# A four-layer hybrid block on one core: the opening by column quarters, and five small reorderings of norms, gates and splits

**Profiler page.** The page is one execution under the profiler, slowest core; times in us unless marked ns, Lnnn a source line. Parts: engine busy times, 40 slices in busy tenths (PEclk is TensorE's granted clock), DMA queues, the critical chain, the costliest instruction groups (busy, mean ns, idle before and its releaser), DMA issues.

```text
span 2578.5 us, 34360 instructions
## 1 busy us (share of the span) xinstructions
PE 2545.6 (99%) x12325; PEld 2058.6 (80%) x12325; DVE 1594.9 (62%) x2481; ACT 1170.3 (45%) x2123; POOL 325.6 (13%) x256
## 2 busy tenths in 40 slices
PE   8999999999999999999999999999999999999998
PEld 6887887788888887887877888888888777887777
DVE  5745767466777336637667457775345777647765
ACT  6433545434333225335353444333246555465463
POOL 1023301020111001225010101110010001110010
PEclk9999999999999999999999999999999999999999
DMA  5443342333333355442343333333323322332222
GB/s 124 102 86 63 83 93 69 63 98 90 98 98 96 98 106 83 93 82 62 90 82 68 77 93 98 98 98 93 99 79 105 82 66 60 85 93 75 81 60 73
DMA packets 416958, 221.93 MB, mean 86 GB/s; under 512 B 52768, under 2 KB 398912, under 8 KB 416576
## 3 DMA queue, kind: packets, MB, share of 16 engines
q1 hardware_dynamic: 416832, 220.26, 35.4%
HBM read 218.12 MB, written 2.10 MB: 85 GB/s over the span
## 4 chain that ended last, share of the span: by engine, by line
PE 92%; DMA 3%; DVE 2%; ACT 2%; issue 1%; POOL 0%; SPq 0%; ACTq 0%; DVEq 0%
PE pg L577 27%; PE pg L579 27%; PE pg L578 27%; PE pm L658 3%; DMA w_raw<-in_w_in_dram 2%; PE pm L2356 1%; PE pm L2237 1%; PE pm L2330 1%; PE pm L2192 1%; PE pm L2140 1%; ACT w_hi L567 1%; DVE w_lo L572 1%; PE pm L2370 1%; PE pm L2397 1%; PE pm L2143 0%
## 5 line engine op out<-in xcount | busy, mean ns | idle before, releaser
L572 DVE TENSOR_TENSOR w_lo<-w_raw,w_hi 128x1024 fp32r<-128x1024 f32 (+3 forms) x440 | 534.4, 1216 | 513.3 <-ACT w_hi L567 511.1
L577 PE MATMUL pg<-h_hi,w_hi 128*128 128x512 f32 x1856 | 738.3, 398 | 1.7 <-DVE conv_in L1776 0.8
L567 ACT ACTIVATE w_hi<-w_raw 128x1024 fp32r<-128x1024 f32 (+3 forms) x440 | 434.9, 989 | 654.3 <-DMA w_raw<-in_w_in_dram 291.5
L579 PE MATMUL pg<-h_hi,w_lo 128*128 128x512 f32 x1856 | 724.1, 390 | 0.0
L578 PE MATMUL pg<-h_lo,w_hi 128*128 128x512 f32 x1856 | 723.5, 390 | 0.0
L577 PEld LDWEIGHTS pg<-h_hi,w_hi 128*128 128x128 f32 x1856 | 349.2, 188 | 75.7 <-issue 5.8
L579 PEld LDWEIGHTS pg<-h_hi,w_lo 128*128 128x128 f32 x1856 | 348.7, 188 | 74.2
L578 PEld LDWEIGHTS pg<-h_lo,w_hi 128*128 128x128 f32 x1856 | 349.3, 188 | 68.8 <-issue 1.0
L577 PE MATMUL pg<-w_hi,h_hi 128*128 128x512 f32 (+2 forms) x448 | 169.2, 378 | 6.3 <-DVE w_lo L572 6.3
L579 PE MATMUL pg<-w_hi,h_lo 128*128 128x512 f32 (+2 forms) x448 | 166.9, 373 | 0.0
L578 PE MATMUL pg<-w_lo,h_hi 128*128 128x512 f32 (+2 forms) x448 | 166.8, 372 | 0.0
(11 more groups left out here) (397 smaller groups left out, 3762.9 us busy)
## 6 DMA issues: line engine op xcount, KB each, us to landing
w_raw<-in_w_in_dram SPq DMA_DIRECT2D x184, 512.0 KB, 5.1
w_raw<-in_ffn_w_up_dram SPq DMA_DIRECT2D x88, 512.0 KB, 3.8
w_raw<-in_w_out_dram SPq DMA_DIRECT2D x32, 512.0 KB, 3.9
w_raw<-in_ffn_w_down_dram SPq DMA_DIRECT2D x32, 512.0 KB, 3.9
w_raw<-in_w_branch_b_dram SPq DMA_DIRECT2D x16, 512.0 KB, 3.9
w_raw<-in_ffn_w_down_dram SPq DMA_DIRECT2D x16, 384.0 KB, 3.4
w_raw<-in_w_branch_a_dram SPq DMA_DIRECT2D x16, 256.0 KB, 2.8
w_raw<-in_w_branch_c_dram SPq DMA_DIRECT2D x16, 256.0 KB, 2.8
```

Of the source, the lines that this page charges most:

```text
L567: nc.scalar.activation(w_hi[:, s % HI, 0:n], w_raw[:, s % RAW, 0:n], ACT.Copy).then_inc(hi_done, 1)
L572: nc.vector.tensor_tensor(w_lo[:, s % RAW, 0:n], w_raw[:, s % RAW, 0:n], w_hi[:, s % HI, 0:n].bitcast(F32), ALU.subtract)\
L577: nc.tensor.matmul(dst, l_hi, r_hi, start=start, stop=False)
L579: return nc.tensor.matmul(dst, l_lo, r_hi, start=False, stop=stop)
```

**Timings so far.**

| | before |
|---|---|
| median of 3 runs | 2581.57 us (2581.38 to 2581.86) |
| profiled execution, its own time | 2580.18 us |
| its span | 2578.5 us |
| PE (TensorE matmuls) busy | 2545.6 us, 99% of the span |
| DVE (VectorE) busy | 1594.9 us, 62% |
| ACT (ScalarE) busy | 1170.3 us, 45% |
| mean granted clock of TensorE | 0.997 |
| chain that ended last | PE 92%, DMA 3%, DVE 2%, ACT 2% |

**Task.**

```python
# first block, twice
h = rmsnorm(x, attn_norm_g[layer]);  proj = h @ w_in[layer]
gm_u, gm_v, ssm_z, ssm_xbc, ssm_dt, da_q, da_k, da_v, gates = split_cols(proj, IN_SIZES)
y_a = chunked_spatial_gating(gelu(gm_u), gelu(gm_v), ...)
y_b = mamba2_mixer(ssm_z, ssm_xbc, ssm_dt, ...)
y_c = diff_attention(da_q, da_k, da_v, ...)
g = sigmoid(gates)
merged = g[0] * (y_a @ w_branch_a) + g[1] * (y_b @ w_branch_b) + g[2] * (y_c @ w_branch_c)
x = x + merged @ w_out
x = x + gated_ffn(rmsnorm(x, ffn_norm_g))
# second block, twice
proj = rms_norm(x, norm_g) @ w_in_2
y = concat(mla_mixer(...), short_conv_mixer(...), swa_mixer(...)) with their gates
x = x + y @ w_out_2
```

**Modification.** The change has five parts.

1. The input is loaded in four column quarters of 256 features for all 512 rows, each followed by one slab of the first weight. Each quarter is transposed, copied, multiplied by the gain and split by itself, the later three behind the first quarter of the slab before. Ahead of and behind the first quarter's transposes stand 8 and 28 transposes of the identity whose results nothing reads (`keep_busy`). The norm's factor of the first layer is spread later, before the last rows of the third slab.
2. Between the two layers of the second block the eight squares are added as a tree of four instructions, the first one earlier, and ahead of a low part that stood before them.
3. The matmuls that sum over features stream 32 copies of the column of ones instead of one; readers take every 32nd column of the bank.
4. The last gate of branch a is copied raw behind the first pair's exponentials and goes through its sigmoid after all pairs.
5. At the end of branch c one low part moves behind a reciprocal, another behind the last merge; the first product of branch b waits for its input tile by tile.

The diff, cut to its core:

```diff
-        def squares_added(dve, j):
-            for i in range(1, KD):
-                dve.wait_ge(S("sq_ready"), KD * (j - 1) + i + 1)
-                wait(dve, S("sq_added"), (KD - 1) * (j - 1) + i - 1)
-                nc.vector.tensor_tensor(sq_sum[:, :], sq_sum[:, :] if i > 1 else sq_apart[:, 0, :], sq_apart[:, i, :], ALU.add).then_inc(S("sq_added"), 1)
+        def squares_added(dve, j, part):
+            done = (KD - 1) * (j - 1)
+            if part == 0:
+                dve.wait_ge(S("sq_ready"), KD * (j - 1) + 4)
+                nc.vector.tensor_tensor(sq_apart[:, 0:2, :], sq_apart[:, 0:2, :], sq_apart[:, 2:4, :], ALU.add).then_inc(S("sq_added"), 1)
+            else:
+                dve.wait_ge(S("sq_ready"), KD * j)
+                nc.vector.tensor_tensor(sq_apart[:, 4:6, :], sq_apart[:, 4:6, :], sq_apart[:, 6:8, :], ALU.add).then_inc(S("sq_added"), 1)
+                dve.wait_ge(S("sq_added"), done + 2)
+                nc.vector.tensor_tensor(sq_apart[:, 0:2, :], sq_apart[:, 0:2, :], sq_apart[:, 4:6, :], ALU.add).then_inc(S("sq_added"), 1)
+                dve.wait_ge(S("sq_added"), done + 3)
+                nc.vector.tensor_tensor(sq_sum[:, :], sq_apart[:, 0, :], sq_apart[:, 1, :], ALU.add).then_inc(S("sq_added"), KD - 4)
+        def sums_of(bank, n):
+            return bank[:, 0:32 * n].rearrange("p (t c) -> p t c", c=32)[:, :, 0]
 
...
-                done = nc.tensor.matmul(bank[:, tt:tt + 1], sq_sum[:, tt * P:(tt + 1) * P], ones[:, 0:1], start=True, stop=True)
+                done = nc.tensor.matmul(bank[:, 32 * tt:32 * tt + 32], sq_sum[:, tt * P:(tt + 1) * P], ones[:, 0:1].broadcast_to([P, 32]), start=True, stop=True)
...
-                act.wait_ge(S(f"x_landed{j}"), 16)
+                for q in (0, 1):
+                    act.wait_ge(S(f"x_landed{2 * (j // TT) + q}"), 16)
...
+            act.wait_ge(setup, 1)
+            nc.scalar.activation(one_col[:, :], ones[:, :], ACT.Square)
             act.wait_ge(setup, 8)
+            def x_highs(q):
+                for i in (2 * q, 2 * q + 1):
+                    act.wait_ge(S("x_tp_left"), i + 1)
+                    x_high(act, 0, i)
+            pm_left(act, PM["sums1"])
+            x_highs(0)
+            split_hi(act, 0, 0, 0, WORDS[0])
             for j in range(TT):
                 x_square(j)
-            pm_left(act, PM["sums1"])
-            act.wait_ge(S("x_tp_left"), TT)
-            for i in range(4):
-                x_high(act, 0, i)
-                if i == 1:
-                    split_hi(act, 0, 0, 0, WORDS[0])
+            split_hi(act, 1, 0, 0, WORDS[1])
+            x_highs(1)
+            split_hi(act, 2, 0, 0, WORDS[2])
+            x_highs(2)
             for j in range(TT, 2 * TT):
                 x_square(j)
-            for tt in range(TT):
-                act.wait_ge(S("x_tp"), TT + tt + 1)
-                nc.scalar.activation(x_t[:, 4:8, tt * P:(tt + 1) * P], pm[:, tt, :].rearrange("p (k n) -> p k n", k=4), ACT.Copy).then_inc(S("x_tp_copied"), 1)
-            split_hi(act, 1, 0, 0, WORDS[1])
-            act.wait_ge(S("x_tp_copied"), TT)
-            for i in range(4, KD):
-                x_high(act, 0, i)
-                if i == 5:
-                    split_hi(act, 2, 0, 0, WORDS[2])
+            act.wait_ge(S("x_summed"), 1)
+            nc.scalar.activation(norm_rms[:, :], x_sum, ACT.Sqrt, bias=eps[:, :], scale=1.0 / D).then_inc(S("x_rms"), 1)
+            split_hi(act, 3, 0, 0, WORDS[3])
+            x_highs(3)
...
                 for tt in range(TT):
+                    if tt == 1:
+                        norm_act(act, 4, 2)
                     if tt == 2:
-                        norm_act(act, 4, 2)
+                        hi_ahead(SL["gv"] + 2)
+                        norm_act(act, 6, 2)
                     nc.scalar.activation(gv[:, tt, :], rows_filled(act, SL["gv"] + 3, UN["gv"], tt, 0), ACT.Identity, scale=norm_inv[:, tt:tt + 1])\
                         .then_inc(bank_free[(UN["gv"] + tt) % BANKS], 1)
-                norm_act(act, 6, 2)
...
-                for i in range(KD):
+                for i in range(KD - 1):
...
+                    if p == 0:
+                        gates(m_val, SL["gate_a"], UN["gate_a"], KD - 1, 1, ACT.Copy)
+                        hi_ahead(SL["gate_a"] + KD - 1)
                     hi_ahead(SL["a"] + p)
+                unit_left(act, UN["gate_a"] + KD - 1)
+                nc.scalar.activation(m_val[:, KD - 1, :], m_val[:, KD - 1, :], ACT.Sigmoid).then_inc(S("gate_a_last"), 1)
...
-            for tt in range(TT):
-                dve.wait_ge(S("x_tp"), tt + 1)
-                nc.vector.tensor_copy(x_t[:, 0:4, tt * P:(tt + 1) * P], pg[:, tt, :].rearrange("p (k n) -> p k n", k=4)).then_inc(S("x_tp_left"), 1)
             pm_left(dve, u)
-            dve.wait_ge(S("x_tp_left"), TT)
-            for i in range(4):
-                x_low(dve, 0, i)
-                if i == 1:
+            def x_copies(q):
+                dve.wait_ge(S("x_tp"), q + 1)
+                for i in (2 * q, 2 * q + 1):
+                    nc.vector.tensor_copy(x_t[:, i, :], (pm[:, 2 + i % 2, :] if q else pg[:, i, :])).then_inc(S("x_tp_left"), 1)
+            for q in range(4):
+                x_copies(q)
+                if q == 3:
+                    dve.wait_ge(S("x_rms"), 1)
+                    nc.vector.reciprocal(norm_inv[:, :], norm_rms[:, :]).then_inc(S("inv_ready"), 1)
+                if q > 0:
+                    split_lo(dve, q, 0, 0, WORDS[q])
+                for i in (2 * q, 2 * q + 1):
+                    x_low(dve, 0, i)
+                if q == 0:
                     split_lo(dve, 0, 0, 0, WORDS[0])
-            dve.wait_ge(S("x_squared"), 2 * TT)
-            nc.vector.tensor_tensor(x_sum, x_ssq[:, 0:TT], x_ssq[:, TT:2 * TT], ALU.add).then_inc(S("x_summed"), 1)
-            split_lo(dve, 1, 0, 0, WORDS[1])
-            for i in range(4, KD):
-                x_low(dve, 0, i)
-                if i == 5:
-                    split_lo(dve, 2, 0, 0, WORDS[2])
...
                 norm_dve(dve, l, PM["spread1"], SL["gv"], 0, 2)
-                lo_ahead(SL["gv"] + 1)
+                if l > 0:
+                    lo_ahead(SL["gv"] + 1)
                 norm_dve(dve, l, PM["spread1"], SL["gv"], 2, 2)
+                norm_dve(dve, l, PM["spread1"], SL["gv"], 4, 2)
+                if l == 0:
+                    lo_ahead(SL["gv"] + 1)
+                norm_dve(dve, l, PM["spread1"], SL["gv"], 6, 2)
                 lo_ahead(SL["gv"] + 2)
-                norm_dve(dve, l, PM["spread1"], SL["gv"], 4, 2)
-                norm_dve(dve, l, PM["spread1"], SL["gv"], 6, 2)
...
+                        if i == KD - 1:
+                            dve.wait_ge(S("gate_a_last"), past("gate_a_last") + 1)
...
-                lo_ahead(SL["gate_c"] + GATES_C_IN, 0, 0)
                 pm_left(dve, PM["sub_last"])
                 nc.vector.reciprocal(sub_inv.rearrange("p h t -> p (h t)"), sub_sum.rearrange("p h t -> p (h t)")).then_inc(S("sub_inv"), 1)
+                lo_ahead(SL["gate_c"] + GATES_C_IN, 0, 0)
...
-                    if i == KD - 2:
-                        lo_ahead(SL["c"] + i, 0, 0)
+                lo_ahead(SL["c"] + KD - 2, 0, 0)
...
+                    if j == 4 and layer + 1 < LAYERS:
+                        squares_added(dve, entry_norm(layer + 1), 0)
                 if layer + 1 < LAYERS:
                     x_low(dve, layer + 1, KD - 1)
+                    squares_added(dve, entry_norm(layer + 1), 1)
                     lo_ahead(SL2["out2"] + KD)
-                    squares_added(dve, entry_norm(layer + 1))
...
-            def x_transposes(j, bank):
-                pe.wait_ge(S(f"x_landed{j}"), 16)
-                for i in range(4):
-                    done = nc.tensor.transpose(bank[:, i * P:(i + 1) * P], x_in[:, j % TT, (4 * (j // TT) + i) * P:(4 * (j // TT) + i + 1) * P], ident)
+            def x_transposes(q):
+                pe.wait_ge(S(f"x_landed{q}"), 16)
+                wait(pe, S("x_tp_left"), 2 * q if q > 1 else 0)
+                for i in (2 * q, 2 * q + 1):
+                    bank = pm[:, 2 + i % 2, :] if q else pg[:, i, :]
+                    for tt in range(TT):
+                        done = nc.tensor.transpose(bank[:, tt * P:(tt + 1) * P], x_in[:, tt, i * P:(i + 1) * P], ident)
                 done.then_inc(S("x_tp"), 1)
 
-            for j in range(TT):
-                x_transposes(j, pg[:, j, :])
+            def keep_busy(n):
+                for _ in range(n):
+                    nc.tensor.transpose(pm[:, 3, 0:P], ident, ident)
+            keep_busy(8)
+            x_transposes(0)
+            keep_busy(28)
...
-                        if l == 0 and j == 0 and tt == 3:
-                            pm_left(pe, PM["sums1"])
-                            for half in range(TT):
-                                x_transposes(TT + half, pm[:, half, :])
+                        if l == 0 and j < 3 and tt == 1:
```

(70 more changed lines are left out.)

**Forecast.** The prediction took TensorE to bound the kernel, busy for 2545.6 of 2578.5 us. The opening's 4.5 us and 5.5 us inside, with 2.0 for the tree, made 10 us: 2571.5 us expected, from 2567.5 to 2577.

**After the run.** New time over old: 0.992, so faster.

The changed kernel takes 2559.84 us (median, 2559.28 to 2560.91) against 2581.48 us before: a ratio of 0.992, with a 95% interval of 0.9903 to 0.9937.

The account below looks back on a forecast made before the run.

Parts of the forecast that it names:

- The opening: Start of the kernel: earlier start, full clock and fewer waits, less about 1 us for moved transposes, gain 4.5 us.
- The first product: First slab's first matmul: starts near 12.9 us instead of 14.72 us, 1.8 us earlier.
- the full clock in the first slab: First slab: extra transposes keep TensorE running from about 4 us, so it runs at full clock, about 2 us.
- waits on the low part: Opening, before the second slab: 2.4 us of waits taken as the stall there; by quarters, VectorE should just keep up.
- The waits inside: First block: gains of perhaps 1.0 us at m_lo, 1.2 us at rinv, about 1.3 us at the exponentials.
- The late sigmoid: Raw gate of branch a: might hold VectorE up, part of the strongest way to a slower kernel, 2587 us; slower 0.05.
- The squares: Second block, between its layers: the tree and its earlier place take 2.0 us of the 2.3 us wait.
- The columns: Sums over features: 32 columns should cost nothing, lasting as long as transposes of 128 columns; no gain counted.

**Why the gain was twice the forecast.**

The kernel became 21.6 us faster (2581.48 to 2559.84 us) where 10 us had been forecast. The main cause: TensorE bounds the kernel, and the change took waits off it and let it work at full clock where it had worked at half, about as much of the one as of the other, and little of it was met again later. TensorE's idle time in the span fell from 32.9 to 17.4 us. Of this, 5.2 us are now filled by the filler transposes, which count as busy, and 10.3 us are waits that are gone. Apart from the fillers, busy time fell by 10.6 us: 2.2 us because the first slab ran at full clock, 4.7 us because two stretches of 3.4 and 6.8 us at half clock inside the kernel vanished (1.5 and 3.2 us by the matched matmuls), and the rest in smaller pieces that were not separated.

Measured part by part, the opening put alone into the kernel before gave 8.1 us; from the changed kernel, undoing the orders of the first block cost 7.1 us, adding the squares serially 3.6 us, and streaming one column 2.8 us. Against the forecast of 4.5, 3.5, 2.0 and 0 us, every part gave more. That these add up to the whole 21.6 us is chance: each carries 1 to 3 us of the spread between executions, and the last three were not measured beside the changed kernel.

**The opening: right in its mechanism, forecast 4.5 us.** The first product was put at 12.9 us and came at 12.32 us, and the full clock in the first slab was put at 2 us: without the filler transposes the kernel took 2562.07 us, 2.2 us more, and its trace lost 2.2 us in that slab. By the start of the third projection the lead was 5.3 us: 2.4 us of the earlier start, 2.2 us of the clock and 1.7 us of a stall ahead of the second slab, less about 1 us for transposes that moved behind the start. The forecast took 2.4 us of waits on the low part for that stall. Only 1.7 us of them stand there; the other 0.7 us stand at the entry of the second layer, with a wait of 0.4 us beside them. The reordered pieces of the norm hold for that layer as well, and in the trace with the opening alone both of its waits were gone. The remaining 1.7 us of the 8.1 us come from waits and stretches at half clock outside the opening, which fell out differently in that execution.

**The waits inside: mis-sized.** Of the waits of 5.7 us at `m_lo`, at the reciprocal and at the exponentials the forecast took 3.5 us (1.0, 1.2 and 1.3), and gave no reason for the shares. With the old orders put back the kernel took 2566.96 us, 7.1 us more, and in its trace the matched matmuls lose 1.4, 1.7 and 2.0 us there, and 0.9 us at branch b, which the sum had left out and of which 0.5 us is met again at the next wait. That is 5.5 us; what that trace lost besides, 3.1 us, stands at a wait for ScalarE in the second layer's attention that these orders do not touch, and at half clock behind it. The late sigmoid that might have held VectorE up cost nothing that TensorE shows.

**The squares: priced by the wait alone.** The tree was put at 2.0 us of a wait of 2.3 us. In the kernel before, 6.8 us at a granted clock of 0.51 stand behind that wait, which cost another 3.2 us: six microseconds after the sums the lead of the changed kernel had risen from 15.0 to 20.7 us, 2.5 of it at the wait. With the squares added serially again, and 32 columns kept, the kernel took 2563.44 us, 3.6 us more; its trace shows the wait (1.8 us) and 3.4 us at half clock behind it. So the wait brings the clock down without one-column sums, and how long it stays down differs between executions. The Trainium skill (TensorE: Matmul & The Clock Gate, section "HAM oscillation — how this bites in real kernels") tells of a kernel that waits for data and then starts its next tile at the slow clock, and prices this at the time of the slow stretch times one half. The traces agree: 6.8 us at half clock cost 3.2 us by the matched matmuls, and 3.4 us cost 1.6 us.

**The columns: the step that was wrong.** The forecast said that sums over 32 columns should cost nothing, since they last as long as others, and so gave them no effect. They do last as long: the row of 24 takes 2.73 us with one column and 2.76 us with 32. But behind the one-column row of the first layer all three traces that have it show 3.4 us at half clock, without any wait ahead, and none of the five with 32 columns does. One such stretch costs 1.5 to 1.7 us. The change in medians was 2.8 us with one column put back, and 1.4 us (unclear by its interval) with 32 columns put alone into the kernel before. In the second layer it is one of three traces with one column and two of five with 32, so there the columns do not decide, and what does is open.

The misses at the squares and at the columns came from one omission: the forecast read the clock in the opening only. The profile's row of slices shows nines throughout, as a stretch of 3.4 or 6.8 us inside a slice of 64 us leaves its digit at 9. Its mean of 0.997 could have told more: the profile gives the opening a granted clock of 1.00, so what the mean lacks stands elsewhere, in these two stretches and in the last few microseconds of the span.

**What to carry to other kernels.**

On a kernel whose TensorE is 99% busy, ask of every wait what the clock does behind it: a wait of 2 us cost nearly 6 us in one trace here. Look at the granted clock in windows of a few microseconds around waits and around rows of matmuls with very few columns, since the slices of a whole run hide such stretches. Where no other work is ready, transposes that nobody reads can bring the clock up for the first slab. Here they held nothing up, as they ended 1.5 us ahead of it, and the clock was still full then.

**What the hardware showed that was not expected.**

A row of 24 float32 matmuls of one column took as long as one of 32 columns (2.73 against 2.76 us), and TensorE counted as busy throughout; still, the clock fell to half behind the one-column rows of the first layer in three of three traces, and in none of five with 32 columns. A wait of 1.8 to 2.3 us with eight short sums behind it was followed by half clock in every trace that had it (four of four), for 3.4 us in three of them and 6.8 us in one; 36 rows of eight such sums without a wait ahead were followed by it in none. A wait of 1.9 us inside the attention of the second layer was followed by it in one trace and not in another. Which of these stretches appear differs between executions of nearly the same program: those of the kernel before have a mean granted clock of 0.996 to 0.999. How much of the spread of several microseconds this explains is not shown, as their times do not follow that mean.
